# First attention of a two-block transformer kernel: order of the memory norm, the head transposes, the group norm and the head squares

## The edit

Semaphore counts aside, the change does this:

- PE turns the memory's rows (`norm(1)`) directly behind the recurrence's last products, ahead of the fifth q/k/v slot; the k heads are turned between that slot's two token tiles and the q heads behind it, both into banks 4 and 5, so that q waits for the copies of k (`qk_ready` 1).
- DVE scales memory tile 0 behind the head sums of c = 1; the split of slot MEM0 moves ahead of the group norm's statistics; `norm_lo(1)` moves between the group norm's statistics and its second half.
- ACT scales memory tile 1 behind the square root of the head sums; the group norm's square root moves behind the copies of the k heads, and the copies of the q heads behind `norm_turned(1)`.
- DVE squares and sums the heads' outputs behind step 11 of the attention, ahead of the last memory output, and waits there for `att_out` 2 (the eight differential units) instead of 3.
- PE's filler ahead of the scores stands at units 0 to 3 too.

```diff
--- before.py
+++ after.py
@@ -927,21 +927,26 @@
             norm_squares(1, ("mem_loaded", 16))
             act.wait_ge(S_("qk_ss"), 2)
             nc.scalar.activation(hss[:, 0:32], hss[:, 0:32], ACT.Sqrt, bias=RMS_EPS, scale=1.0 / HD).then_inc(S_("qk_std"), 1)
+            norm_hi(1)
+            side_out(QKV0 + 3, 1)
+            split_all(MEM0)
+            side_out(QKV0 + 4, 0)
+
+            def heads_out(dst, gain):
+
+                act.wait_ge(S_("qk_tr"), 1 if dst else 2)
+                for b in range(2):
+                    ins = nc.scalar.activation(qkT[:, dst, 2 * b:2 * b + 2, :].rearrange("p h s -> p (h s)"),
+                                               ps[:, 4 + b, :], ACT.Copy, scale=gain)
+                ins.then_inc(S_("qk_ready"), 1)
+
+            heads_out(1, pc("da_k"))
             act.wait_ge(S_("rw_var"), 1)
             nc.scalar.activation(rw_st[:, 8:16], rw_st2[:, 0:8], ACT.Sqrt, bias=RW_GN_EPS, scale=1.0 / HD).then_inc(
                 S_("rw_gnstd"), 1)
-            side_out(QKV0 + 3, 1)
-            split_all(MEM0)
-            side_out(QKV0 + 4, 0)
-            act.wait_ge(S_("qk_tr"), 1)
-            for a in (1, 0):
-                for b in range(2):
-                    ins = nc.scalar.activation(qkT[:, a, 2 * b:2 * b + 2, :].rearrange("p h s -> p (h s)"),
-                                               ps[:, (4, 0)[a] + b, :], ACT.Copy, scale=pc("da_k") if a else qgain)
-            ins.then_inc(S_("qk_ready"), 1)
-            norm_hi(1)
             side_out(QKV0 + 4, 1)
             norm_turned(1)
+            heads_out(0, qgain)
             split_all(MEM0 + 1)
             side_out(MEM0, 0)
             attention_step(*ATT1, 0)
@@ -959,7 +964,7 @@
                 split_hi(OUT0, part_)
                 if i < 2:
                     attention_step(*ATT1, 5 + i)
-            act.wait_ge(S_("qk_tr"), 2)
+            act.wait_ge(S_("qk_tr"), 3)
             nc.scalar.activation(mqT.rearrange("p j s -> p (j s)"), ps[:, 6, :], ACT.Copy, scale=mqgain)
             nc.scalar.activation(mkT.rearrange("p j s -> p (j s)"), ps[:, 7, :], ACT.Copy, scale=pc("mem_k")).then_inc(
                 S_("qk_ready"), 1)
@@ -1533,6 +1538,8 @@
                     S_("u_ready"), 1)
                 dve.wait_ge(S_("qk_squared"), c + 1)
                 head_sums(c).then_inc(S_("qk_ss"), 1)
+                if c:
+                    norm_scale(1)
                 if c == 0:
                     dve.wait_ge(S_("qk_ss"), 1)
                     dve.wait_ge(S_("rw_state"), 1)
@@ -1566,7 +1574,7 @@
             link(tt(ys, ys, m_.unsqueeze(2).broadcast_to([P, 8, HD]), ALU.subtract))
             link(tt(y2, ys, ys, ALU.mult))
             nc.vector.tensor_reduce(v2_, y2, AX.X, ALU.add).then_inc(S_("rw_var"), 1)
-            norm_scale(1)
+            norm_lo(1)
             dve.wait_ge(S_("rw_gnstd"), 1)
             link(nc.vector.reciprocal(rw_st2[:, 8:16], rw_st[:, 8:16]))
             link(tt(ys, ys, rw_st2[:, 8:16].unsqueeze(2).broadcast_to([P, 8, HD]), ALU.mult))
@@ -1579,8 +1587,6 @@
             link(tt(ys, ys, y2, ALU.add))
             tt(mixed[:, :, 512:768], yt, g_tok, ALU.mult)
 
-            split_all(MEM0)
-            norm_lo(1)
             for i, part_ in enumerate(PIECES):
                 attention_step(*ATT1, i)
                 split_lo(MEM0 + 1, part_)
@@ -1605,13 +1611,15 @@
             for i, part_ in enumerate(PIECES):
                 attention_step(*ATT1, 5 + i)
                 split_lo(OUT0, part_)
-            attention(*ATT1, first=8)
-
-            dve.wait_ge(S_("att_out"), ATT1[1] // QUAD)
+            for i in range(8, ATT1[1]):
+                attention_step(*ATT1, i)
+
+            dve.wait_ge(S_("att_out"), DA_UNITS // QUAD)
             o_da = mixed[:, :, 0:512]
             link(tt(sq_buf, o_da, o_da, ALU.mult))
             nc.vector.tensor_reduce(hss[:, 0:8], sq_buf.rearrange("p t (g e) -> p (t g) e", e=P), AX.X, ALU.add
                                     ).then_inc(S_("head_ss"), 1)
+            attention(*ATT1, first=ATT1[1])
             dve.wait_ge(S_("head_std"), 2)
             link(nc.vector.reciprocal(hrs[:, 0:8], hss[:, 0:8]))
             for t in range(T):
@@ -1954,7 +1962,7 @@
                     pe.wait_ge(S_("att_max"), u if inside(u) and woven(u) else u - 1)
                 if woven(u) >= 0 and (not un["t"] or woven(u) == 9):
                     pe.wait_ge(S_("evacuated"), evac_until(q_slot(u)))
-                if QUAD <= u < HYB_ATT[0]:
+                if u < HYB_ATT[0]:
                     keep_busy(ps[:, scores_bank(u), :], 1)
                 for m in range(2):
                     o = slice(HD * m, HD * m + HD)
@@ -2284,20 +2292,25 @@
                 ins.then_inc(S_("rw_out"), 1)
                 if c == 0:
                     side_proj(QKV0 + 3, 0)
+            def turn_heads(v):
+
+                for h in range(4):
+                    for t in range(T):
+                        o = S * (h % 2) + P * t
+                        ins = flip(ps[:, 4 + h // 2, o:o + P], v[:, t, P * h:P * h + P])
+                ins.then_inc(S_("qk_tr"), 1)
+
+            norm(1)
             side_proj(QKV0 + 4, 0)
             pe.wait_ge(S_("rw_y_out"), T)
             pe.wait_ge(S_("qk_scaled"), 1)
-            for a in (1, 0):
-                for h in range(4):
-                    for t in range(T):
-                        o = S * (h % 2) + P * t
-                        ins = flip(ps[:, (4, 0)[a] + h // 2, o:o + P], (q_da, k_da)[a][:, t, P * h:P * h + P])
-            ins.then_inc(S_("qk_tr"), 1)
+            turn_heads(k_da)
             side_proj(QKV0 + 4, 1)
             pe.wait_ge(S_("qk_ready"), 1)
-            norm(1)
+            turn_heads(q_da)
             side_proj(MEM0, 0, 1)
             side_proj(MEM0, 1, None, range(0, 3))
+            pe.wait_ge(S_("qk_ready"), 2)
             attention_step(*ATT1, 0)
             side_proj(MEM0, 1, None, range(3, KD))
             attention_step(*ATT1, 1)
@@ -2316,7 +2329,7 @@
                         ins = flip(ps[:, 6 + a, o:o + P], v[:, t, P * j:P * j + P])
             ins.then_inc(S_("qk_tr"), 1)
             attention_step(*ATT1, 7)
-            pe.wait_ge(S_("qk_ready"), 2)
+            pe.wait_ge(S_("qk_ready"), 3)
             attention(*ATT1, 8)
             keep_busy(ps[:, 0, :], 16)
             norm(2, ("mixed_ready", 1))
```

## The program it belongs to

```python
h = rms_norm(x, attn_norm); proj = h @ w_in
q_da, k_da, v_da, rw_cols, q_mem = split(proj)
o_da  = diff_attention(q_da, k_da, v_da, ...)      # 4 heads, q and k normed per 64 columns
o_rw  = rwkv7_time_mix(rw_cols, ...)               # recurrence, then group norm per head, gate
mem_n = rms_norm(mem, mem_norm)
o_mem = memory_attention(q_mem, mem_n, w_mem_kv)   # 4 heads, keys and values from mem
x = x + concat(o_da, o_rw, o_mem) @ w_out          # then experts, then the second block
```

## The kernel as it stood

| | us |
|---|---|
| median of 3 runs (1583.1 to 1587.89) | 1586.2 |
| the profiled execution | 1588.31 |
| its span, from the first to the last instruction | 1586.5 |
| PE busy in the span | 1519.1 (96%) |
| DVE busy | 1177.7 (74%) |
| ACT busy | 815.0 (51%) |
| mean granted clock of PE | 0.98 of full |

### One profiled run, no edit

How to read it: one execution, slowest core, us unless ns; L and a number is a source line. 1 busy time by engine, 2 the same in 40 slices (tenths; PEclk the granted TensorE clock), 3 DMA queues, 4 the chain that set the end, 5 groups by cost and what they waited for, 6 DMA issues and landing times.

```text
span 1586.5 us, 27289 instructions
## 1 busy us (share of the span) xinstructions
PE 1519.1 (96%) x9232; PEld 1340.3 (84%) x9232; DVE 1177.7 (74%) x1830; ACT 815.0 (51%) x1302; POOL 49.6 (3%) x59
## 2 busy tenths in 40 slices
PE   6999888999999999999999999999999999999997
PEld 6888777898888978888898888888888888888886
DVE  5865665889798978777757677777877774677776
ACT  6523554777677764344544654434434445553342
POOL 1030000000000000000000200000000000000000
PEclk9999799999999999999999999999999999999999
DMA  7312241899799967655542455665655542365552
GB/s 268 120 40 67 82 149 42 301 350 330 291 332 351 341 249 250 189 184 185 163 154 81 153 191 187 198 186 172 199 180 190 186 159 80 120 199 191 182 186 76
DMA packets 82150, 299.69 MB, mean 189 GB/s; under 512 B 9278, under 2 KB 9406, under 8 KB 81952
## 3 DMA queue, kind: packets, MB, share of 16 engines
q1 hardware_dynamic: 79632, 289.97, 54.3%
q0 software_dynamic: 2160, 8.66, 1.7%
q10 hardware_dynamic: 288, 0.12, 0.0%
HBM read 297.59 MB, written 1.11 MB: 188 GB/s over the span
## 4 chain that ended last, share of the span: by engine, by line
PE 86%; DVE 8%; ACT 3%; issue 1%; DMA 1%; DVEq 0%; POOL 0%; SPq 0%; POOLq 0%; ACTq 0%
PE ps L2051 18%; PE ps L1785 15%; PE ps L1787 15%; PE ps L1786 15%; PE ps L2049 10%; PE ps L2048 3%; PE ps L1791 2%; DVE w_lo L1094 2%; PE ps L1993 1%; PE ps L1961 1%; ACT w_hi L637 1%; DMA raw<-in_wstream 1%; DVE xT L1152 1%; PE ps L2239 1%; PE ps L2069 1%
## 5 line engine op out<-in xcount | busy, mean ns | idle before, releaser
L1094 DVE TENSOR_TENSOR w_lo<-raw,w_hi 128x1024 fp32r<-128x1024 f32 x549 | 654.4, 1222 | 175.9 <-ACT w_hi L637 174.2
L637 ACT ACTIVATE w_hi<-raw 128x1024 fp32r<-128x1024 f32 x549 | 551.0, 1055 | 293.5 <-PE ps L1787 249.9
L2051 PE MATMUL ps<-xT,w_hi 128*128 128x512 f32 x1232 | 439.1, 396 | 0.0
L2049 PE MATMUL ps<-xT,w_lo 128*128 128x256 f32 x1408 | 364.8, 279 | 0.0
L1785 PE MATMUL ps<-w_hi,xT 128*128 128x256 f32 (+2 forms) x864 | 268.8, 311 | 9.6 <-DVE w_lo L1094 7.0
L2049 PEld LDWEIGHTS ps<-xT,w_lo 128*128 128x128 f32 x1408 | 265.3, 188 | 14.3
L2051 PEld LDWEIGHTS ps<-xT,w_hi 128*128 128x128 f32 x1232 | 231.2, 188 | 47.6
L1787 PE MATMUL ps<-w_hi,xT 128*128 128x256 f32 (+2 forms) x864 | 258.5, 299 | 0.0
L1786 PE MATMUL ps<-w_lo,xT 128*128 128x256 f32 (+2 forms) x864 | 258.0, 299 | 0.0
L1785 PE MATMUL ps<-w_hi,h_hi 128*128 128x512 f32 x480 | 188.2, 392 | 4.4 <-DVE h_lo L1337 4.4
L1785 PEld LDWEIGHTS ps<-w_hi,xT 128*128 128x128 f32 x864 | 166.3, 193 | 28.4 <-issue 23.2
(11 more groups left out here) (339 smaller groups left out, 1637.9 us busy)
## 6 DMA issues: line engine op xcount, KB each, us to landing
raw<-in_wstream SPq DMA_DIRECT2D x549, 512.0 KB, 4.7
arena<-bias_rows POOLq DMA_DIRECT2D x2, 2048.0 KB, 13.4
const<-in_const POOLq DMA_DIRECT2D x1, 1112.0 KB, 7.6
x_res<-in_x SPq DMA_DIRECT2D x2, 512.0 KB, 4.4
arena<-in_mem POOLq DMA_DIRECT2D x1, 1024.0 KB, 6.4
out<-arena SPq DMA_DIRECT2D x2, 512.0 KB, 2.7
smallw<-in_smallw POOLq DMA_DIRECT2D x1, 768.0 KB, 4.6
prow<-in_prow POOLq DMA_DIRECT2D x1, 512.0 KB, 5.2
```

Of the source, the lines that this page charges most:

```text
L637: nc.scalar.activation(w_hi[:, slot, lo:hi], raw[:, slot, lo:hi], ACT.Copy).then_inc(S_(f"hi_{part_}"), 1)
L1094: tt(w_lo[:, slot, lo:hi], raw[:, slot, lo:hi], w_hi[:, slot, lo:hi].bitcast(F32), ALU.subtract).then_inc(S_(f"lo_{part_}"), 1)
L2049: low = mm(bank[:, 0:S], w_lo[:, s, c:c + P], xT_hi[:, k, :], start=False, stop=False)
L2051: last = mm(bank, w_hi[:, s, c:c + P], both, start=False, stop=k == KD - 1)
```

## On the chip

Change in run time: -0.25%.

| kernel | median, us | fastest to slowest | runs |
|---|---|---|---|
| before | 1585.78 | 1583.10 to 1587.89 | 13 |
| changed | 1581.83 | 1577.31 to 1588.44 | 13 |

The ratio is 0.9975, with a 95% interval of 0.9965 to 0.9986: 3.95 us less where 5.0 were forecast. Two later measurements of the same kernel, each beside the kernel before on one chip, gave 0.9950 (0.9932 to 0.9969) and 0.9964 (0.9947 to 0.9980). None of the three intervals reaches 1. In us the three gains are 3.95, 6.43 and 5.02; their mean is 0.37%, beside the 0.32% of the forecast.

A forecast was written before the change was run, and what follows sets the result against it. PE, with 86% of the chain's span, was taken as the bound, so only its waits count. 4.35 - 1.2 + 1.85 = 5.0 us off the median 1586.2 gave 1581.2 us, range 1577.8 to 1584.8.

The forecast's parts named there:

- The memory rows, 4.35 us: Memory transposes directly behind the recurrence let PE start the memory matmuls at 159.05 instead of 163.4: gain 4.35 us.
- I take 6.4, to 152.9: PE's 16 memory transposes and 24 tile 0 matmuls, partly at the lower clock, take 6.4 us, ending at 152.9.
- this new wait of ACT is just covered: ACT's group norm root is done at 156.4, PE's tile 1 at 156.8, later by 0.4 us.
- case (e): DVE is late with the group norm's variance, ACT waits beyond PE's 156.8; at 2 us of it 1583.2; chance 0.08.
- The group norm's second half: Behind the transposed rows, its 4.35 us on DVE are covered by idle time; 0.3 us late for first scores, unfelt.
- Case (c): Part of the gain is eaten between the pairs as DVE becomes the bound: 2 to 3 us left, 1583.7; chance 0.12.
- The fillers, 1.2 us: Four more filler matmuls ahead of the scores of pairs 0 to 3 cost 1.2 us, bounds 0 to 2.9.
- (a): Fillers lift the clock ahead of the last memory slot, whose tile 1 gains 2.3 us more: 1578.9; chance 0.15.
- The head squares, 1.85 us: Squares and sums in DVE's idle 3.34 us; PE's transposes then wait only for 16 fillers: gain 1.85 us.
- What lies between moves with its start: DVE's run from the second scores on and PE's until 188.57 shift with their start.
- Case (b): The clock falls as the memory matmuls begin; 11 lose 0.145 us each, 1.6 us: 1582.8; chance 0.15.
- case (d): Lower clock holds from 146.46 through all 48 matmuls of the first memory slot: 8.3 us slower, 1594; chance 0.05.

The follow-up runs named there:

- e7: The changed kernel, unchanged, measured a second time beside the kernel before: 1580.12 us, ratio 0.9950.
- e8: The changed kernel without its four new fillers ahead of the scores of pairs 0 to 3, measured once more: 1579.51 us, ratio 0.9953 to the kernel before.
- e14: The changed kernel, unchanged, measured a third time beside the kernel before: 1580.71 us, ratio 0.9964.
- e6: The changed kernel with ACT's group norm root behind the transposed rows, no new fillers, and 10 instead of 16 end fillers: 1576.22 us, ratio 0.9932 to before.
- e1: The kernel before with only the head squares moved ahead of the last memory output: 1584.19 us, ratio 0.9991.
- e2: The changed kernel with the head squares back in the old place and without the four new fillers: 1579.88 us, ratio 0.9958 to the kernel before.
- e3: The changed kernel without the four new fillers ahead of the scores of pairs 0 to 3: 1578.70 us, ratio 0.9957 to the kernel before.
- e12_all_again: The same kernel as e6, measured once more: 1578.08 us, ratio 0.9953 to the kernel before.
- e4: The changed kernel with ACT's wait and group norm root moved behind the copies of the transposed memory rows: 1580.54 us, ratio 0.9958 to the kernel before.
- e9: The kernel before with only the four new fillers ahead of the scores of pairs 0 to 3: 1587.42 us, ratio 0.9998.

## Looking back

### Why the prediction held, and where it did not

The time was forecast at 1581.2 and came at 1581.83, 1580.12 and 1580.71: gains of 3.95, 6.43 and 5.02 us where the sum said 5.0. Point by point:

- **The memory rows, 4.35 us.** Measured 16.64 to 11.99 or 12.22, so 4.4 to 4.65 at the start of the matmuls, and 4.45 at the second scores with two fillers already paid. The mechanism was right, and the size too low by some tenths. ACT began the transposed rows 10.11 (changed) or 10.33 us behind R (e7), not 157.3 - 146.46 = 10.84, and took 3.02 us for all eight, not 3.40; without new fillers the second scores came at 22.09 (e8), 4.69 sooner than before. From ACT's first row to PE's first matmul it was 1.9 us, more than the 0.88 + 0.86 of the sum.
- **"I take 6.4, to 152.9": this step failed in the changed kernel's profile.** I let the lower clock fall either on the transposes or on the matmuls behind. It fell on neither, and PE took 4.46 us. In the two later profiles of the same kernel (e7, e14) it fell on the transposes, and PE took 6.11 and 6.12. With this step fell **"this new wait of ACT is just covered"**: the wait holds only while the transposes are slow (e7: covered). With fast ones ACT holds back PE's rows, for 1.36 us (11.99 against e6's 10.63). That is case (e) with its cause turned round: DVE was on time to a hundredth, PE was early. I had written that 0.4 us is all a faster PE could gain, and saw in it a limit of the gain, not a fault in the order that one moved line mends.
- **The group norm's second half: right.** No idle time of DVE ahead of the first scores, 1.66 us ahead of the second. Case (c) is out.
- **The fillers, 1.2 us: nearly right in size.** 0.43 to 0.47 for the first two (forecast 0.48), 0.97 for all. That they may lift the clock (a) showed in one of four profiles with them in the new order and in none of the seven without, which is too few to call it their effect. No time shows that they pay.
- **The head squares, 1.85 us: right to two hundredths** in all seven profiles that have the edit and sixteen fillers (3.74 to 3.77 instead of 5.60), and the fillers were indeed late next: six of them cost 1.05 us.
- **"What lies between moves with its start": not in these rows.** From the slot end to the fillers the changed kernel took 26.25 us, the one before 24.40. The 1.85 us lost are as large as what the end of the change brings. They are not the change's: e14, the same instructions, took 23.98, and e1, with the front of the kernel before, took 25.86. So the profile shows 3.96 us at the out-projection (74.90 to 70.94) where the sum said 5.0, and e14's shows 8.1.
- **Case (b)** showed in two profiles of the front (e2, e3) in full, **case (d)** in none: ten slow memory matmuls in a row were the most seen, of the 35 from which it decides.

The Trainium skill (TensorE: Matmul & The Clock Gate, section Part 1: The HAM clock gate) was weighed ahead of the run. It says of a kernel's start that the number of matmuls that run slow differs from one run of the same kernel to the next. The traces show the like in mid-kernel: the 16 transposes took 1.92, 3.37 and 3.52 us in three profiles of the changed kernel.

So the forecast was close in part by luck, because terms offset each other. In every profile of the new order one stretch or another besides the last memory slot ran at the lower clock, and the cases that I gave as alternatives are what single executions show in turn: something like (e) and then (a) in the changed kernel, (b) in two kernels whose instructions up to there are the same. The timed runs behind the median have no timeline, so how often each case stands in it is open. Between the two kernels the forecast's mechanisms hold; between two profiles they can hide behind 6 us of something else.

The experiments also point to a better version. With the root behind the rows, no new fillers and ten at the end, the time is 1576.22 beside the change's 1580.12 on one chip, and with the gap fillers added 1577.93 beside 1580.71 on another: 3.9 and 2.8 us faster than the change, and 10.3 and 7.8 faster than before (e12_all_again, measured without the changed kernel beside it: 7.5). The intervals of the ratios overlap in both pairs, so that it beats the kernel before is shown, and by how much it beats the change is not.

### What to carry to other kernels

When a wait is put ahead of work that another engine needs, price it at both speeds of that engine: a cover that consists of slow instructions is gone as soon as they run fast, and moving the wait behind the needed work cost nothing here (second scores at 22.57 in e4, 22.56 in e7). Fillers belong in an engine's idle time and must end before it does, so after each edit that shortens the wait they fill they have to be counted anew. For a gain below a per cent, compare stretches behind a common landmark in several profiles of both kernels, and let timed medians, not one span, decide.

### What the chip showed that I had not expected

- **One kernel, the clock in other places.** A slow stretch fell on the transposes (e7, e14 and four others), on the matmuls behind the memory rows (e2, e3, and six matmuls of e9), on a part of the stretch from the slot end to the end fillers, which then took 25.84 to 26.25 us and not 24.4 (changed, e1, e4, e6, e7, e9), or in the last attention, where it cost 104.04 - 98.18 = 5.9 us, 0.37% of the time and more than the 5.0 us forecast for the whole change.
- **The start of the memory transposes goes with their clock.** In the new order they were fast in all four profiles with R from 144.0 to 144.4, slow in all six with R from 145.7 to 147.0, and fast at 147.29. Why R itself moves by 3.6 us between executions I haven't followed up.
- **The growth in the middle.** The changed kernel was 3.1 us ahead at the norm behind the first attention (240.03 against 243.14) and 5.9 at 1286 us, though no instruction between was changed. It isn't the change's either: this part took 1049.20 us in the profile before and 1046.41 in the changed one, but 1046.62 in e1, whose front is that of the kernel before, and 1047.73 in e2. Over the fourteen profiles it lies between 1046.15 and 1049.20; what moves it is open.
